# The first projection units of a streaming-encoder block, paired and fetched in the order of use

### What does this kernel compute?

```python
h = concatenate([meta, x], axis=1)              # 16 meta tokens, 2048 real ones, 2048 features
hn = rms_norm(h, norm_gain)                     # h * rsqrt(mean(h * h) + EPS) * gain, float32
q, k, v, g_attn, u_pool, g_pool = split(hn @ w_in, ...)   # 1024, 128, 128, 1024, 1024, 1024
q = rope(q.reshape(B, L, 16, 64), pos)          # x1*cos - x2*sin, x2*cos + x1*sin
k = rope(k.reshape(B, L, 2, 64), pos)
a = swa_sink_attention(q, k, v, sinks)          # chunks of 64, a band of two chunks and the meta tokens
p = multiscale_pool(u_pool, pool_w, pool_scale) # trailing means of 2, 4, 8, 16 tokens
h = h + concatenate([a * silu(g_attn), p * silu(g_pool)], -1) @ w_out
out = rms_norm(h, final_norm_gain)[:, 16:]
```

### What does the change do?

- The first four units are now `q` 0 and `q` 1 of the first two pairs of k-tiles. They are fetched and split in halves by k-tile: x of k-tile 0, its weights for `q` 0, its weights for `q` 1, x of k-tile 1, and so on, all on SyncE's queue (before, x of k-tiles 0 and 1 went over ScalarE's queue). The two column blocks gather in banks of their own, 0 and 1 and 5 and 7.
- Units below number 10 do the products with the high weights first and wait for the low weights after them.
- Queries are rotated with the plain tables, as soon as they are copied out of their banks; ScalarE and VectorE multiply by the root when they split the result. The rescaled tables (`rope_q`) are gone.
- The units of `q` 1 that are left start two places later, so the sums of squares and the root move two places later; keys stay at place 23, the queries' transposes are at 22 and 27 (before 21 and 27).

```diff
+PAIRED = 2
+FIRST = 2 * PAIRED
...
     for i in range(KV_UNITS):
         s += [("q", 0, 2 * i), ("q", 0, 2 * i + 1), ("kv", 0, i)]
-    s += [("q", 1, i) for i in range(Q_UNITS)]
+    s[:2] = [("q", g, i) for i in range(PAIRED) for g in range(2)]
+    s += [("q", 1, i) for i in range(PAIRED, Q_UNITS)]
...
-AT_Q1, AT_OUT = AT["q", 1, 0], AT["out", 0, 0]
+AT_Q1, AT_OUT = AT["q", 1, PAIRED], AT["out", 0, 0]
+Q_BANKS = ((0, 1), (5, 7))
...
+ROTATE_AT = (AT["q", 0, Q_UNITS - 1] + 2, AT["q", 1, Q_UNITS - 1] + 1)
 RSTD_AT = AT_Q1 + 2
 RSTD_ROW_AT = AT_Q1 + 4
-K_AT = AT_Q1 + 11
-Q_AT = (AT_Q1 + 9, AT_Q1 + 15)
+K_AT = AT_Q1 + 9
+Q_AT = (AT_Q1 + 8, AT_Q1 + 13)
 SCORES_AT = (30, 36, 44, 53)
+HIGH_FIRST = 10
...
+        def first_unit(k, g):
+            return 2 * (k // 2) + g
...
-            for n in range(FIRST):
-                for half in range(2):
-                    k, cols = 2 * n + half, ts(half, BANK)
-                    sp.dma_start(raw_buf(n)[:, cols], weights[n, :, cols]).then_inc(w_first[k], 16)
-                    if k >= FIRST_X_ACT:
-                        sp.dma_start(xt[:, k, :], x_t[n, :, half, :]).then_inc(x_first[k], 16)
+            for k in range(FIRST):
+                sp.dma_start(xt[:, k, :], x_t[k // 2, :, k % 2, :]).then_inc(x_first[k], 16)
+                for g in range(2):
+                    n, cols = first_unit(k, g), ts(k % 2, BANK)
+                    sp.dma_start(raw_buf(n)[:, cols], weights[n, :, cols]).then_inc(w_first[2 * k + g], 16)
...
             def queries(g):
                 for t in range(TILES):
                     group_done(AT["q", g, Q_UNITS - 1], t, 0 if g == 0 else 3)
-                    copy(q_tok[:, t, ts(g, BANK)], ps[:, t, :]).then_inc(q_evac, 1)
+                    copy(q_tok[:, t, ts(g, BANK)], ps[:, Q_BANKS[g][t], :]).then_inc(q_evac, 1)
...
             def queries_high(g):
                 act.wait_ge(q_rot, g + 1)
                 if g > 0:
 
                     act.wait_ge(q_tp, TILES * g)
-                copy(qhl[:, :, :, 0, :], q_tok[:, :, ts(g, BANK)].rearrange("p t (h d) -> p t h d", d=DH)
-                     ).then_inc(q_hi, 1)
+                act.wait_ge(rstd_ready, 1)
+                for t in range(TILES):
+                    copy(qhl[:, t, :, 0, :], q_tok[:, t, ts(g, BANK)].rearrange("p (h d) -> p h d", d=DH),
+                         nrm[:, 1, 1 + t:2 + t]).then_inc(q_hi, 1)
...
-            for k in range(FIRST_X_ACT):
-                n, half = divmod(k, 2)
-                act.dma_start(xt[:, k, :], x_t[n, :, half, :]).then_inc(x_first[k], 16)
             act.wait_ge(zeroed, 1)
             nc.scalar.activation(fin[:, 0, 0:1], half_c[:, 0:1], ACT.Exp)
-            for n in range(FIRST):
-                split(n)
+            act.wait_ge(gain_in, 16)
+            for k in range(FIRST):
+                input_high(k)
+                for g in range(2):
+                    act.wait_ge(w_first[2 * k + g], 16)
+                    n, cols = first_unit(k, g), ts(k % 2, BANK)
+                    copy(wh[:, n, cols], raw_buf(n)[:, cols]).then_inc((half_high, w_high)[k % 2], 1)
...
-                if n == RSTD_AT + 4:
+                if n == RSTD_AT + 2:
                     queries_high(0)
                 if n == K_AT + 1:
                     keys_high()
-                if n == Q_AT[1] - 1:
+                if n == Q_AT[0] + 2:
                     queries_high(1)
                 for g in range(2):
...
-            def scale_rope():
+            def rotate_queries(g):
 
                 dve.wait_ge(const_in, 16 * N_CONST)
-                dve.wait_ge(rstd_ready, 1)
-                for t in range(TILES):
-                    tsc(rope_q[:, t, :], rope[:, 1 + t, :], nrm[:, 1, 1 + t:2 + t], None, ALU.mult
-                        ).then_inc(rope_scaled, 1)
-
-            def rotate_queries(g):
-
-                dve.wait_ge(rope_scaled, TILES)
                 dve.wait_ge(q_evac, TILES * (g + 1))
+                if g > 0:
+
+                    dve.wait_ge(q_rot, g)
                 q = q_tok[:, :, ts(g, BANK)]
                 q5 = q.rearrange("p t (h s d) -> p t h s d", s=2, d=HALF)
                 r5 = q_sin[:].rearrange("p t (h s d) -> p t h s d", s=2, d=HALF)
 
                 def table(i, n):
-                    return rope_q[:, :, ts(i, HALF)].unsqueeze(2).broadcast_to([P, TILES, n, HALF])
+                    return rope[:, 1:1 + TILES, ts(i, HALF)].unsqueeze(2).broadcast_to([P, TILES, n, HALF])
...
             def queries_low(g):
-                dve.wait_ge(q_hi, g + 1)
-                tt(qhl[:, :, :, 1, :], q_tok[:, :, ts(g, BANK)].rearrange("p t (h d) -> p t h d", d=DH),
-                   qhl[:, :, :, 0, :].bitcast(F32), ALU.subtract).then_inc(q_lo, 1)
+                for t in range(TILES):
+                    dve.wait_ge(q_hi, TILES * g + t + 1)
+                    stt(qhl[:, t, :, 1, :], q_tok[:, t, ts(g, BANK)].rearrange("p (h d) -> p h d", d=DH),
+                        nrm[:, 1, 1 + t:2 + t], qhl[:, t, :, 0, :].bitcast(F32), ALU.mult, ALU.subtract
+                        ).then_inc(q_lo, 1)
...
             dve.wait_ge(gain_in, 16)
 
-            for k in range(2 * FIRST):
-                n, half = divmod(k, 2)
-                dve.wait_ge((half_high, w_high)[half], n + 1)
-                cols = ts(half, BANK)
-                tt(wl[:, n, cols], raw_buf(n)[:, cols], wh[:, n, cols].bitcast(F32), ALU.subtract
-                   ).then_inc((half_low, w_low)[half], 1)
+            for k in range(FIRST):
                 input_low(k)
+                for g in range(2):
+                    n, cols = first_unit(k, g), ts(k % 2, BANK)
+                    dve.wait_ge((half_high, w_high)[k % 2], n + 1)
+                    tt(wl[:, n, cols], raw_buf(n)[:, cols], wh[:, n, cols].bitcast(F32), ALU.subtract
+                       ).then_inc((half_low, w_low)[k % 2], 1)
...
+            def early_unit(n, i, cols, banks, x_h, x_l):
+
+                u_h, u_l = unit(n, cols)
+                kn = UNIT // cols
+                pe.wait_ge(w_high, n + 1)
+                for t, bank in enumerate(banks):
+                    for kk in range(kn):
+                        k, o = kn * i + kk, ps[:, bank, 0:cols]
+                        mm(o, x_h(k, t), u_h[:, kk, :], start=k == 0, stop=False)
+                        mm(o, x_l(k, t), u_h[:, kk, :], start=False, stop=False)
+                pe.wait_ge(w_low, n + 1)
+                for t, bank in enumerate(banks):
+                    for kk in range(kn):
+                        last = mm(ps[:, bank, 0:cols], x_h(kn * i + kk, t), u_l[:, kk, :], start=False, stop=False)
+                last.then_inc(unit_done, 1)
+
             def token_unit(n, i, cols, banks, x_h, x_l, free):
+                if n < HIGH_FIRST:
+                    early_unit(n, i, cols, banks, x_h, x_l)
+                    return
...
+            def first_units():
+
+                for k in range(FIRST):
+                    half = k % 2
+                    for g in range(2):
+                        n = first_unit(k, g)
+                        u_h, u_l = unit(n, BANK)
+                        outs = [(ps[:, bank, :], t) for t, bank in enumerate(Q_BANKS[g])]
+                        pe.wait_ge(x_hi, k + 1)
+                        pe.wait_ge((half_high, w_high)[half], n + 1)
+                        for o, t in outs:
+                            mm(o, own(act_h)(k, t), u_h[:, half, :], start=k == 0, stop=False)
+                        pe.wait_ge(x_lo, k + 1)
+                        for o, t in outs:
+                            mm(o, own(act_l)(k, t), u_h[:, half, :], start=False, stop=False)
+                        pe.wait_ge((half_low, w_low)[half], n + 1)
+                        for o, t in outs:
+                            last = mm(o, own(act_h)(k, t), u_l[:, half, :], start=False, stop=False)
+                        if half == 1:
+                            last.then_inc(unit_done, 1)
...
-            for n in range(FIRST):
-                first_unit(n)
-                between(n)
+            first_units()
...
-                    token_unit(n, i, BANK, (0, 1), own(act_h), own(act_l),
-                               lambda t: pe.wait_ge(q_evac, t + 1) if a == 1 else None)
+                    token_unit(n, i, BANK, Q_BANKS[a], own(act_h), own(act_l), lambda t: None)
```

More of the change, by code:

```diff
@@ L147, in _split_times @@
 def _split_times():
-    times, done = [], 2
+    times, done = [], FIRST
     for n in range(UNITS):
@@ L187 @@
 F_SUM, F_BASE, F_MS, F_RSTD = range(PARTS, PARTS + 4)
-FIRST = 2
-FIRST_X_ACT = 2
 WARM_UP = 4
@@ L254, in build @@
         rope = sb("rope", [P, 1 + TILES, 3 * HALF], where=region)
-        rope_q = sb("rope_q", [P, TILES, 3 * HALF], where=region)
         region.close()
@@ L294, in build @@
             sem("gain_in"), sem("const_in"), sem("zeroed"), sem("ident_ready"), sem("h_in"))
-        x_first = [sem(f"x_first{k}") for k in range(2 * FIRST)]
```

(53 more changed lines are left out.)

### Where does the old version spend its time?

How to read it: one execution, slowest core, us unless ns; L and a number is a source line. 1 busy time by engine, 2 the same in 40 slices (tenths; PEclk the granted TensorE clock), 3 DMA queues, 4 the chain that set the end, 5 groups by cost and what they waited for, 6 DMA issues and landing times.

```text
span 338.1 us, 5120 instructions; the slowest of 8 cores (335.5 to 338.3 us)
## 1 busy us (share of the span) xinstructions
PE 325.1 (96%) x1969; PEld 289.8 (86%) x1969; DVE 235.0 (69%) x331; ACT 185.6 (55%) x333; POOL 58.4 (17%) x59
## 2 busy tenths in 40 slices
PE   4999999999999999999999999999999999999990
PEld 3799998888888889999999989888888888888890
DVE  1788955399996797188786878988876556655412
ACT  3788665663664562644846465775545453445222
POOL 0000587400000020041174512000000020020300
PEclk9699999999999999999999999999999999999998
DMA  6999985006688465055545433665677765865033
GB/s 168 312 329 316 309 284 169 7 0 240 173 276 248 162 196 161 39 188 134 180 148 165 142 109 126 200 198 205 231 225 233 225 223 190 249 180 193 0 124 124
DMA packets 19768, 62.42 MB, mean 185 GB/s; under 512 B 2720, under 2 KB 3488, under 8 KB 19616
## 3 DMA queue, kind: packets, MB, share of 16 engines
q1 hardware_dynamic: 19312, 61.83, 57.0%
q10 hardware_dynamic: 432, 0.27, 0.3%
HBM read 60.00 MB, written 2.10 MB: 184 GB/s over the span
## 4 chain that ended last, share of the span: by engine, by line
PE 86%; issue 4%; DVE 4%; ACT 2%; DMA 2%; ACTq 0%; POOLq 0%; POOL 0%; DVEq 0%
PE ps L1128 18%; PE ps L1070 17%; PE ps L1071 17%; PE ps L1072 17%; PE ps L1129 9%; DMA xt<-in_x_t 2%; DVE wl L768 2%; PE ps L1215 1%; PE ps L1214 1%; PE ps L1117 1%; PE ps L1228 1%; PE ps L1226 1%; PE ps L1189 1%; PE ps L1120 1%; PE ps L1123 1%
## 5 line engine op out<-in xcount | busy, mean ns | idle before, releaser
L768 DVE TENSOR_TENSOR wl<-raw,wh 128x1024 fp32r<-128x1024 f32 x72 | 94.4, 1319 | 43.2 <-ACT wh L505 43.1
L505 ACT ACTIVATE wh<-raw 128x1024 fp32r<-128x1024 f32 (+1 forms) x76 | 77.6, 1035 | 44.7 <-DMA raw<-in_weights 27.8
L1128 PE MATMUL ps<-act,wh 128*128 128x512 f32 x256 | 90.9, 399 | 0.0
L1129 PE MATMUL ps<-act,wl 128*128 128x256 f32 x256 | 71.8, 280 | 0.0
L1128 PEld LDWEIGHTS ps<-act,wh 128*128 128x128 f32 x256 | 48.2, 188 | 11.1
L1129 PEld LDWEIGHTS ps<-act,wl 128*128 128x128 f32 x256 | 48.4, 189 | 0.0
L1070 PE MATMUL ps<-act,wl 128*128 128x258 f32 (+3 forms) x128 | 36.8, 287 | 0.0
L1071 PE MATMUL ps<-act,wh 128*128 128x258 f32 (+3 forms) x128 | 36.3, 283 | 0.0
L1072 PE MATMUL ps<-act,wh 128*128 128x258 f32 (+3 forms) x128 | 36.2, 283 | 0.0
L1070 PE MATMUL ps<-wh,act 128*128 128x512 f32 (+1 forms) x104 | 35.7, 343 | 0.0
L1071 PE MATMUL ps<-wh,act 128*128 128x512 f32 (+1 forms) x104 | 35.5, 341 | 0.0
(11 more groups left out here) (157 smaller groups left out, 625.4 us busy)
## 6 DMA issues: line engine op xcount, KB each, us to landing
raw<-in_weights SPq DMA_DIRECT2D x88, 512.0 KB, 4.5
h<-in_weights SPq DMA_DIRECT2D x12, 512.0 KB, 11.1
h<-in_x_own SPq DMA_DIRECT2D x4, 512.0 KB, 6.2
out<-h SPq DMA_DIRECT2D x8, 256.0 KB, 3.2
xt<-in_x_t SPq DMA_DIRECT2D x6, 256.0 KB, 13.5
raw<-in_weights SPq DMA_DIRECT2D x4, 256.0 KB, 6.5
halo_t<-in_x_halo_t SPq DMA_DIRECT2D x4, 256.0 KB, 12.3
fg<-in_fgain SPq DMA_DIRECT2D x1, 1024.0 KB, 7.3
```

Of the source, the lines that this page charges most:

```text
L505: return nc.scalar.activation(dst, src, ACT.Copy, scale=scale)
L768: tt(split_slot(n, wl, xw_l), raw_buf(n), split_slot(n, wh, xw_h).bitcast(F32), ALU.subtract).then_inc(w_low, 1)
L1128: mm(ps[:, bank, :], w_h, act[:, k, :, HALO:COLS], start=k == 0, stop=False)
L1129: return mm(ps[:, bank, 0:TOK], w_l, act_h[:, k, HALO:COLS], start=False, stop=k == KT - 1)
```

### How fast was the old version?

| | |
|---|---|
| time, three runs | 341.31 us median, 340.83 to 343.23 |
| the profiled execution | 340.6 us; span 338.1 us on the page (335.5 to 338.3 us over the cores) |
| span of cores 0, 1, 4 | 338.3, 335.5, 338.1 us |
| first real matmul (L1117) on cores 0, 1, 4 | at 8.33, 6.83, 8.22 us |
| busy, slowest core | TensorE 325.1 us, VectorE 235.0, ScalarE 185.6, GpSimd 58.4 |
| chain that ended last | TensorE 86%, DMA 2%, VectorE 4%, ScalarE 2%, issue 4% |

### What was predicted before the run?

TensorE, busy 325.1 of 338.1 us, was taken to bound the kernel. 341.3 - 3.3 (earlier start) - 1.3 (full rate sooner) + 0.5 (waits) = 337.2, with relaxed waits 336.8 us; range 334.6 to 339.0.

### What happened to the run time?

Faster: a run takes 0.6% less time than it did.

The changed kernel takes 0.994 times the time of the kernel before (95% interval 0.9925 to 0.9956), that is 2.0 us less: 339.3 us on the scale of the 341.31 us before. Forecast were 336.8 us and a range of 334.6 to 339.0 us; the time lies just above the range and the gain is less than half of the 4.5 us forecast.

A forecast was written before the change was run, and what follows sets the result against it.

The forecast's parts named there:

- What the change does to the beginning reaches the end.: Whole kernel: TensorE waits for almost nothing after its first real matmul, so a changed start reaches the end, save new waits.
- The first real matmul near 5 us instead of 8.33 us.: Start: first x piece goes ahead of the weights on SyncE's queue, landing by about 4 us; removes 3.3 us.
- Half of the slow pairs' cost, 1.3 us, saved because the gap closes.: First six matmul pairs, at half the later rate: full rate comes after fewer real matmuls, saving half of 2.6 us.
- Only the first two k-tiles may wait, about 0.5 us.: First units: transfers take 1.9 us per k-tile against 2.7 us of matmuls, so waits cost only about 0.5 us.
- Core 1 gains less, but the slowest cores set the time.: Across cores: core 1 already starts at 6.83 us and gains less, but the slowest cores decide the time; no size given.
- Nothing from the other parts: High halves first and rotation without the root: they move work of engines with slack, counted as zero.
- a little less for the relaxed waits: End of the sum: relaxed waits take the time from 337.2 to 336.8 us.
- The forecast's way to slower: Around 75 us: sums of squares come two units later, full VectorE holds up weight splits, time 343 us.

### Why was the prediction wrong, and what the runs showed?

The forecast was 336.8 us, a gain of 4.5 us; the change gives 0.994 of the time before, 2.0 us. The direction was right. The main cause of the small gain: **TensorE now starts 3 us sooner but then waits for its bytes**, 1.5 us on average before the first key unit (the first unit of key and value weights, behind the rebuilt ones) where the forecast had 0.5 us. After the change the eight cores that start at 4.7 to 5.2 us have their first key unit at 19.3 us on average; the four that start at 6.0 to 6.5 us, as their first weights came later, have it at 19.0 us. Starting sooner no longer moves the end of the first units.

Means over cores, in us. "Waits" are TensorE's idle times between the first real matmul and the first key unit; "slower pairs" is what is left of that stretch after 0.227 us for each matmul, the first pairs at half rate above all. Where 24 more matmuls lie ahead of the key unit, their 5.45 us are taken off its start:

| | cores | first real matmul | waits | slower pairs | first key unit |
|---|---|---|---|---|---|
| before | 8 | 7.6 | 0.4 | 1.9 | 15.3 |
| before, cores 0, 2, 4, 7 | 4 | 8.3 | 0.05 | 2.5 | 16.3 |
| changed | 12 | 5.35 | 1.5 | 1.4 | 19.2 less 5.45: 13.8 |
| changed, 1 MB of early weights left out | 6 | 5.6 | 0.5 | 1.4 | 18.4 less 5.45: 13.0 |
| changed, first x fetched late as before | 8 | 8.4 | 0 | 1.9 | 21.2 less 5.45: 15.8 |
| before, x fetched first | 8 | 5.7 | 3.3 | 1.9 | 16.3 |
| before, longer warm-up | 8 | 8.4 | 1.2 | 0.4 | 15.5 |

1. *"What the change does to the beginning reaches the end."* Right. From the first key unit to the last residual the cores of before took 313.5 to 314.2 us, and those of the changed kernel, with the 5.45 us added, 314.0 to 314.8 us, but for one that waited 2.3 us for output weights and took 317.6. So what a core had won at its key unit it had at the end, but for 0.4 us (point 6).
2. *The first real matmul near 5 us instead of 8.33 us.* Right on eight of twelve cores; on the other four it came at 6.0 to 6.5 us. The mean of 5.35 us costs 0.35 us of the forecast gain.
3. *Half of the slow pairs' cost, 1.3 us, saved because the gap closes.* The size was right: 2.5 us became 1.4. The reason is only half shown. 1024 columns in 0.85 us is the 1.2 GHz level, in 0.46 us about the 2.4 GHz level. After 6 to 8 us of warm-up instead of 3.8, in the kernel before, all eight cores had every pair from the second on at 0.46 us. The Trainium skill, "TensorE: Matmul & The Clock Gate", Part 1, says that the half rate is the default and that activity releases it; the traces agree. But the gap alone did not decide: of the four cores of the changed kernel with a gap of 1.0 to 1.6 us two ran at half rate for 3.5 to 4 us and two not at all, and of the eight with a gap of 0.3 us or none some had two or three slow pairs. Nor did the saving count by itself: with the longer warm-up alone the time was 0.9997 of before.
4. *"Only the first two k-tiles may wait, about 0.5 us."* This is the step that failed, a mis-sized term. TensorE waited 1.5 us on average and up to 3.2 us, at the third k-tile too and on five cores at the key unit itself. The sum put the first key unit at 17.7 us; it came at 19.2 us on average and at 21.3 us on one core. Of the 1.5 us between 17.7 and 19.2 the waits are 1.0, the later first weights 0.35. The forecast set the average of the transfers, 1.9 us for a k-tile, against matmuls of 2.7 us. Its own figure for the first 9 us, 168 GB/s, is 1.5 MB, little more than two k-tiles of 640 KB; in the changed kernel it was 153 to 214 GB/s over the twelve cores, on the core with the latest key unit 153, followed by 166 GB/s up to 12 us instead of 329.
5. *Core 1 gains less, but the slowest cores set the time.* Too simple. The cores that used to be late win 2.4 to 2.8 us at the first key unit, the others 0.5 to 0.8 us; but which core is last now depends on how its bytes came. Core 2, which had started at 8.65 us in the profile of before, started at 4.93, waited 3.2 us, then ran at half rate for 3.4 us and had its first key unit at 21.3 us. The profile of before already showed that an early start is waited away. Its cores 3 and 6 started at 6.6 and 6.8 us at full rate, waited 1.7 and 1.6 us, and had their key unit at 14.3 and 14.4 us, like cores 1 and 5, which ran their first pairs at half rate and waited for nothing. Timeline of core 3 before:

```profile
6.57 0.70 PE L1117 MATMUL ps<-wh,act 128*128 128x512 f32 x2 [1.64 <-ACT act L505]
...
8.86 0.70 PE L1117 MATMUL ps<-wh,act 128*128 128x512 f32 x2 [0.67 <-ACT act L505]
...
14.29 0.36 PE L1070 MATMUL ps<-wh,act 128*128 128x256 f32 x1 [1.07 <-DVE wl L768]
```

6. *Nothing from the other parts*, and a little less for the relaxed waits (0.4 us in the sum). It went the other way by 0.4 us: from the first key unit to the last residual it is 314.2 us on eleven of the cores, before 313.8. On all twelve the second rotation now holds up the emptying of a bank (1.1 to 1.8 us from the keys' transposes to the next gate instead of 0.57), and in return a wait of 0.3 to 0.4 us for the split queries, on two of eight cores, is gone. The order with the low weights last was not tried alone.
7. *Not in the forecast.* Cores in step at the end have longer last stores: 4.6 to 5.4 us from the last issue to the end instead of 3.3 to 3.9. It takes part of the gain where the slowest cores are in step. With stores cut to a quarter in both kernels the change still brought 1.8 us and not 2.9, with intervals of 0.3% on each ratio. So this is probably not the main loss.

By these means, an estimate, the 2.5 us that are missing are 1.0 for the waits, 0.35 for the later first weights, 0.15 for slower pairs and 0.8 for point 6; what is left, 0.2 us, is not parted between the stores and the spread of the cores.

The forecast's way to slower, VectorE falling behind around 75 us, did not happen beyond the wait of point 6.

That bytes bound the beginning is shown from three sides. With x fetched first but the units not paired, the first matmul came at 5.7 us on average and the key unit 1.0 us later than before, with 3.3 us of waits; the time was 1.0012 of before. With the whole change but x fetched late, nothing was waited for, and the time was 1.0016. And with 1 MB of early weights left out of the changed kernel the waits fell from 1.5 to 0.5 us, at the same cost of slower pairs. So the gain of 0.994 needs both: the order brings the early start, and pairing asks for 53 KB a matmul in place of 64. Pairing and the fetch order without the other parts were not tried. Still open: why some cores run their first pairs at half rate and others do not, and why the first transfers come at half the later rate.

### What carries over to other kernels?

Before counting an earlier start as a gain, lay the bytes that each step needs beside the bytes that have landed by then in that stretch, and use the start's own rate and not the later one. An earlier start, a warm engine and more work per byte are worth little one by one: each alone gave nothing here. And read all cores, before the change too: the time is that of the slowest, and a core that happens to start sooner may show already what an earlier start is worth.

### What did the runs show of the hardware?

- Two cores of a pair (0 and 1, 4 and 5) that issue their last stores within 0.6 us of each other need 4.5 to 5.4 us from the last issue to the end, with all four cores of the die within 1.2 us; more than 2 us apart, 3.3 to 3.7 us. Before, cores 1 and 3, and 5 and 6, were within 0.2 us of each other but in different pairs, and needed 3.3 to 3.5 us. That it is the pair that shares, and not all four cores of a die, was not tried by itself. The Trainium skill, "HBM Reference", Specifications, says that the two cores of a domain share its bandwidth; these traces fit that.
- After 3.8 us of warm-up matmuls the first real ones ran at the 1.2 GHz level for 3.5 to 4 us on two cores with gaps of 1.0 and 1.6 us, and at the 2.4 GHz level at once on two others with gaps of 1.2 and 1.5 us.
- The granted clock does not always show the half rate: before, from 9 to 11 us, it reads 0.50 on cores 2 and 4 and 1.00 on cores 0 and 7, while pairs take 0.85 us on all four.
- After waits of 1.3 and 2.0 us in the first units the granted clock of a core fell to 0.50 from 15 to 18 us; with the long warm-up, after waits of 1.8 and 1.9 us, it was 0.50 from 18 to 20 us on two others. A core of the changed kernel that waited 2.1 us stayed at 1.00. From 30 to 45 us all these cores were at 1.00.
